# Attention weights of all units turned by VectorE and DRAM instead of TensorE, with both values products placed later

### What does this kernel compute?

```python
def diff_attention(q, k, v, lam):                       # B
    s = jnp.einsum('bhtqd,bhtkd->bhtqk', qblk, k) * scale
    p = jax.nn.softmax(s, axis=-1)
    w = p[:, :, 0] - lam * p[:, :, 1]
    return jnp.einsum('bhqk,bhke->bhqe', w, v)
...
def dilated_window_attention(q, k, v, dilation, half):  # C, for dilations 1, 4, 16
    s = jnp.where(valid, s, -1e30)
    p = jnp.exp(s - logsumexp(s))
...
    o_b = rms_norm(diff_attention(qb, kb, vb, lam), diff_norm_g) * (1.0 - lam_init)
    wts = jax.nn.softmax(jnp.stack(lses, axis=0), axis=0)
    o_c = jnp.einsum('gbhs,gbhsd->bhsd', wts, jnp.stack(outs, axis=0))
    y = jnp.stack([o_a * silu(a_g), o_b * silu(b_g), o_c * silu(c_g)], axis=2)
    z = jnp.einsum('bsgw,gwd->bsgd', y, w_branch)
    return x + (jnp.sum(jax.nn.sigmoid(merge) * z, axis=2)) @ w_out
```

### Which lines change?

All twelve units now go the way of units 4 to 7: a reciprocal on VectorE (`inverse`), a scaling on ScalarE (`scale`), for B a combination on VectorE, a 32x32 transpose on VectorE (`turn_32`), then six sends to DRAM and returns by the DMA queue of SP. TensorE's transposes (`turn_weights`), ScalarE's copies (`turned`) and VectorE's `weights` go. The two query blocks of a pair are now the even and odd rows of 256 queries (`query_block`), so the two units of a pair lie interleaved in its buffer and DRAM pieces are 256 elements long instead of 64; the mask for C is laid out to match. There is a third pair buffer. Both values products move: B's from ahead of `scores(5)` to behind `scores(7)` and four more filling steps; C's stays last. The sends and returns lie between the last weight loads of the group.

```diff
-VIA = list(range(4,8))
-BY_PE = [u for u in range(12) if u not in VIA]
-PAIRS = len(VIA) // 2
+UNITS = 12
+PAIRS = UNITS // 2
+PAIR_BUFFERS = 3
+ROWS_AHEAD = 2 * P + 1
 FILLERS = ["cg", "m0", "m1", "m2", "m3", "m4", "m5"]
 BY_DVE = ["ag", "bg", "cg"]
...
-def steps_of_weights():
-
-    return sum(2 if u in VIA else 3 for u in range(4)) + sum(1 for u in range(4, 12) if u not in VIA)
+def query_block(t, b):
+
+    first = 2 * P * (b // 2) + b % 2
+    return t[:, first:first + 2 * P - 1:2]
+
+
+def rows_past(b):
+
+    return 2 * P * (b // 2) + b % 2
 
 
...
+        pair_spare = sb("pair_spare", [P, 2, 2, S])
 
         proj = [bank("proj0"), bank("proj1")]
...
-            return t.rearrange("p n s -> p (n s)").rearrange("p (c k n j) -> p k c n j", c=4, k=QB, n=2)[:, :, :, n, :]
-
...
+            return t.rearrange("p n s -> p (n s)").rearrange("p (c k j n) -> p k c j n", c=4, k=QB, n=2)[:, :, :, :, n]
+
+        def by_pair(t):
+
+            return t.rearrange("p k s -> p (k s)").rearrange("p (m a e) -> p m a e", m=2, a=4)
+
+        def keys_of(t, k):
+
+            return t.rearrange("p k s -> p (k s)").rearrange("p (a k e) -> p a k e", a=8, k=QB)[:, :, k, :]
+
+        def in_eighths(t):
+
+            return t.rearrange("p (a e) -> p a e", a=8)
...
-            return group[:, 8:10, :] if m == 1 else w
...
+            return (w, pair_spare[:, 0, :, :], pair_spare[:, 1, :, :])[m % PAIR_BUFFERS]
...
             def send(G, m):
 
                 sp.wait_ge(*turned_32.at(G, 2 * m + 2))
-                sp.dma_start(turned_d[m, :, :, :].rearrange("x p j -> p x j"), pair_buffer(m)[:, :, :].rearrange("p n s -> p (n s)").rearrange(
-                    "p (x j) -> p x j", j=64)).then_inc(sent[m].sem, 16)
+                sp.dma_start(turned_d[m, :, :], pair_buffer(m)[:, :, :].rearrange("p n s -> p (n s)")).then_inc(sent[m].sem, 16)
...
             def bring(G, m):
...
-                u = VIA[2 * m]
-                if u == 4:
+                if m == 2:
                     sp.wait_ge(*c_parts.at(G, 1))
                     apart(sp)
+                if m == 4:
+                    sp.wait_ge(*out_done.at(G, 3))
+                    apart(sp)
                 sp.wait_ge(*sent[m].at(G, 16))
-                weights = paired(wt1 if u < 8 else wt)
+                weights = by_pair(wt1 if m in (2, 3) else wt)
                 for c in range(4):
-                    sp.dma_start(weights[32 * c:32 * c + 32, u % 4 // 2, :, :].rearrange("i k (a j) -> i (k a) j", j=64),
-                                 turned_d[m, QB * c:QB * c + QB, :, :].rearrange("x (a i) j -> i (x a) j", i=32)).then_inc(back.sem, 16)
+                    sp.dma_start(weights[32 * c:32 * c + 32, m % 2, :, :],
+                                 turned_d[m, :, :].rearrange("(a i) (c e) -> i c a e", a=4, c=4)[:, c, :, :]).then_inc((back_b if m < 2 else back_c).sem, 16)
...
                         unit(L, i * GU + (4 + j), arrival(4 + j)[0])
+                        if j == 13:
+                            send(L * NG + i, 0)
+                        if j == 14:
+                            bring(L * NG + i, 0)
+                            send(L * NG + i, 1)
+                            bring(L * NG + i, 1)
+                            send(L * NG + i, 2)
                         if j == 15:
-                            send(L * NG + i, 0)
-                    send(L * NG + i, 1)
-                    bring(L * NG + i, 0)
-                    bring(L * NG + i, 1)
+                            bring(L * NG + i, 2)
+                    send(L * NG + i, 3)
+                    bring(L * NG + i, 3)
+                    send(L * NG + i, 4)
+                    bring(L * NG + i, 4)
+                    send(L * NG + i, 5)
+                    bring(L * NG + i, 5)
                 for row in range(BRANCH_ROW + RAW, ROWS_LAYER):
                     sp.wait_ge(*split_done.at(L, row - RAW + 1))
...
                         src, k = (score[j % 2][:, :], 1.0) if j < 8 else (sneg[:, j % 2, :], -1.0)
                         act.activation(probs[:, j % 4, :], src, ACT.Exp, bias=negmax[:, j:j + 1], scale=k,
                                        accum_out=sums[:, j:j + 1]).then_inc(exp_done.sem, 1)
 
-                    def turned(u):
-                        act.wait_ge(*turn_done.at(G, BY_PE.index(u) + 1))
-                        if u == 8:
-                            act.wait_ge(*out_done.at(G, 3))
-                        part = wt[:, :, u * P:u * P + P] if u < 4 else paired(wt)[:, u % 4 // 2, :, u % 2 * P:u % 2 * P + P]
-                        act.activation(part, turn[u % 2][:, :].rearrange("p (k q) -> p k q", k=QB),
-                                       ACT.Copy).then_inc(wt_ready.sem, 1)
-
                     def scale(u):
 
                         j = 2 * u if u < 4 else u + 4
-                        act.wait_ge(*rs_ready.at(G, VIA.index(u) + 1))
+                        act.wait_ge(*rs_ready.at(G, u + 1))
                         act.activation(probs[:, j % 4, :], probs[:, j % 4, :], ACT.Copy, scale=rs[:, j:j + 1]).then_inc(scaled.sem, 1)
 
...
                     for u in range(4):
                         exp(2 * u + 2)
                         exp(2 * u + 3)
+                        scale(u)
                         if u == 0:
                             high_parts(1)
                             act.wait_ge(*out_done.at(G, 1))
                             act.activation(mbank[:, :], obank[:, :], ACT.Square).then_inc(sq_done.sem, 1)
                             act.activation(sq_high, obank[:, :], ACT.Square).then_inc(sq_high_done.sem, 1)
-                        turned(u)
-                        if u == 0:
                             copy_high(1)
                             tanh_gate(2, "cg")
                         if u == 1:
                             copy_low(1)
                         if u >= 2:
                             merge_gate(u - 2)
+                    scale(4)
+                    exp(10)
+                    scale(5)
+                    exp(11)
+                    scale(6)
+                    exp(12)
+                    scale(7)
+                    exp(13)
+                    merge_gate(2)
+                    scale(8)
+                    exp(14)
+                    scale(9)
+                    exp(15)
+                    scale(10)
+                    scale(11)
                     act.wait_ge(*out_done.at(G, 3))
                     act.activation(sqb[:, :], obank[:, :], ACT.Square).then_inc(sq_done.sem, 1)
                     act.wait_ge(*out_done.at(G, 2))
                     act.activation(sq_high, obank[:, :], ACT.Square).then_inc(sq_high_done.sem, 1)
-                    scale(4)
-                    exp(10)
-                    scale(5)
-                    exp(11)
-                    merge_gate(2)
-                    scale(6)
-                    exp(12)
-                    scale(7)
-                    exp(13)
+                    merge_gate(3)
                     act.wait_ge(*out_done.at(G, 2))
                     grp.did(act.activation(rr[:, 0, :], mbank[:, :], ACT.Ln, bias=cst[:, 0:1]))
                     act.wait_ge(*out_done.at(G, 4))
                     grp.did(act.activation(rr[:, 1, :], obank[:, :], ACT.Ln, bias=cst[:, 0:1]))
                     grp.last()
                     act.activation(rr[:, :, :], rr[:, :, :], ACT.Exp, scale=-0.5).then_inc(r_done.sem, 1)
-                    turned(8)
-                    turned(9)
-                    merge_gate(3)
-                    exp(14)
-                    exp(15)
-                    turned(10)
                     merge_gate(4)
-                    turned(11)
                     merge_gate(5)
                     grp.close()
...
-                        dve.wait_ge(*scaled.at(G, VIA.index(u) + 1))
+                        dve.wait_ge(*scaled.at(G, u + 1))
                         if u < 4:
-                            dve.wait_ge(*rs_ready.at(G, VIA.index(u) + 1))
+                            dve.wait_ge(*rs_ready.at(G, u + 1))
                             grp.did(dve.scalar_tensor_tensor(probs[:, j % 4, :], probs[:, (j + 1) % 4, :], rs[:, j + 1:j + 2], probs[:, j % 4, :],
                                                              ALU.mult, ALU.add))
                             grp.last()
-                        if u >= 2:
-                            dve.wait_ge(*w_free(G, u))
-                        dve.transpose(by_quarter(pair_buffer(VIA.index(u) // 2)[:, :, :], u % 2), probs[:, j % 4, :].rearrange("p (k c j) -> p k c j", k=QB, c=4)).then_inc(turned_32.sem, 1)
+                        if u % 2 == 0 and u // 2 >= PAIR_BUFFERS:
+                            dve.wait_ge(*sent[u // 2 - PAIR_BUFFERS].at(G, 16))
+                        dve.transpose(by_quarter(pair_buffer(u // 2)[:, :, :], u % 2), probs[:, j % 4, :].rearrange("p (k c j) -> p k c j", k=QB, c=4)).then_inc(turned_32.sem, 1)
 
```

(137 more changed lines are left out.)

### Where does the old version spend its time?

How to read it: one execution, slowest core, us unless ns; L and a number is a source line. 1 busy time by engine, 2 the same in 40 slices (tenths; PEclk the granted TensorE clock), 3 DMA queues, 4 the chain that set the end, 5 groups by cost and what they waited for, 6 DMA issues and landing times.

```text
span 1215.0 us, 17501 instructions
## 1 busy us (share of the span) xinstructions
PE 1193.5 (98%) x5764; PEld 975.3 (80%) x5764; DVE 701.6 (58%) x1077; ACT 442.5 (36%) x800; POOL 836.4 (69%) x598
## 2 busy tenths in 40 slices
PE   7999999999999999999999999999999999999997
PEld 5887888788878887788888778887888788777886
DVE  6676328632763375687558852484257434749853
ACT  6425523552354146100253463246314531450011
POOL 5787367737773877688849863976388548856881
PEclk9999999999999999999999999999999999999998
DMA  6333623453344335474234362526252615265621
GB/s 245 99 110 115 183 97 112 130 149 104 112 145 125 121 95 169 151 277 156 92 144 139 101 177 78 159 85 179 75 171 79 198 54 155 91 185 211 231 78 70
DMA packets 119950, 165.39 MB, mean 136 GB/s; under 512 B 73696, under 2 KB 77280, under 8 KB 119520
## 3 DMA queue, kind: packets, MB, share of 16 engines
q1 hardware_dynamic: 96960, 119.83, 30.9%
q10 hardware_dynamic: 22944, 44.98, 11.6%
HBM read 122.83 MB, written 25.17 MB: 122 GB/s over the span
## 4 chain that ended last, share of the span: by engine, by line
PE 94%; DVE 3%; issue 1%; DMA 0%; ACT 0%; POOLq 0%; ACTq 0%; POOL 0%; DVEq 0%
PE proj L1252 56%; PE proj L1356 10%; PE turn L1499 4%; PE score L1499 3%; PE score L1409 2%; PE mbank L1426 2%; PE obank L1426 2%; PE score L1410 2%; PE turn L1419 2%; PE mbank L1499 2%; PE obank L1499 2%; PE proj L1270 1%; PE obank L1445 1%; PE mbank L1244 1%; DVE yl L1163 1%
## 5 line engine op out<-in xcount | busy, mean ns | idle before, releaser
L501 POOL TENSOR_TENSOR wl<-raw_w,wh 128x512 fp32r<-128x512 f32 x352 | 504.9, 1455 | 31.7 <-POOL wh L492 31.7
L1252 PE MATMUL proj<-hh,wh 128*128 128x512 f32 x1016 | 400.8, 394 | 0.5 <-DVE big L1190 0.5
L492 POOL TENSOR_SCALAR wh<-raw_w 128x1024 fp32r<-128x1024 f32 x176 | 217.6, 1236 | 266.7 <-issue 94.1
L1252 PE MATMUL proj<-hh,wl 128*128 128x512 f32 x1016 | 396.4, 390 | 0.0
L1252 PE MATMUL proj<-hl,wh 128*128 128x512 f32 x1016 | 395.9, 390 | 0.0
L1252 PEld LDWEIGHTS proj<-hh,wh 128*128 128x128 f32 x1016 | 190.8, 188 | 40.3 <-issue 1.3
L1252 PEld LDWEIGHTS proj<-hh,wl 128*128 128x128 f32 x1016 | 190.7, 188 | 40.3
L1252 PEld LDWEIGHTS proj<-hl,wh 128*128 128x128 f32 x1016 | 190.9, 188 | 38.4
L612 ACT ACTIVATE six<-big 128x512 f32<-128x512 f32 x23 | 14.4, 626 | 194.2 <-DVE big L1190 194.2
L1001 DVE TENSOR_TENSOR group<-big,group 128x512 f32<-128x512 f32 x24 | 37.5, 1615 | 71.8 <-ACT big L709 71.4
L1041 DVE CUSTOM_DVE_ANT_0 six<-score,lmask 128x512 f32<-128x512 f32 x64 | 42.6, 683 | 57.5 <-PE score L1410 57.5
(11 more groups left out here) (246 smaller groups left out, 1948.7 us busy)
## 6 DMA issues: line engine op xcount, KB each, us to landing
raw_w<-weights SPq DMA_DIRECT2D x175, 512.0 KB, 3.3
gate_scratch<-gstage ACTq DMA_DIRECT2D x48, 256.0 KB, 2.4
six<-gate_scratch ACTq DMA_DIRECT2D x16, 768.0 KB, 4.8
big<-big ACTq DMA_DIRECT2D x64, 128.0 KB, 4.3
yh<-yh ACTq DMA_DIRECT2D x64, 128.0 KB, 2.4
big<-turn_scratch SPq DMA_DIRECT2D x64, 128.0 KB, 3.2
turn_scratch<-w SPq DMA_DIRECT2D x8, 512.0 KB, 4.2
turn_scratch<-group SPq DMA_DIRECT2D x8, 512.0 KB, 3.3
```

The lines of the kernel that those rows point to most:

```text
L492: pool.tensor_scalar(wh[:, slot, :, :], src, 1.0, 1.0, ALU.mult, ALU.mult).then_inc(pool_high.sem, 1)
L501: ins = pool.tensor_tensor(wl[:, slot, half, :], src[:, half, :], wh[:, slot, half, :].bitcast(F32), ALU.subtract)
L1252: last = pe.matmul(dst, a[:, slot, k, :], b[:, k, :], start=(k == 0 and a is wh and b is hh), stop=(k == KT - 1 and a is wl))
```

### How fast was the old version?

| what | value |
|---|---|
| time, median of 3 runs | 1217.0 us (1216.69 to 1217.02) |
| the profiled execution's own time | 1216.84 us |
| its span | 1215.0 us |
| granted TensorE clock, mean | 0.997 |
| PE busy | 1193.5 us, 98% |
| DVE busy | 701.6 us, 58% |
| ACT busy | 442.5 us, 36% |
| POOL busy | 836.4 us, 69% |
| PE share of the chain that ended last | 94% |
| DMA packets, bytes | 119950, 165.39 MB; 73696 under 512 B |

### What happened to the run time?

The edit cost 7.2% of the run time.

The kernel after the change takes 1304.0 us (median of six runs, 1298.7 to 1313.3) against 1217.0 us before: a ratio of 1.072, with a 95% interval of 1.070 to 1.074, or 87 us more.

The account below looks back on a forecast made before the run. TensorE was taken to bound the stage: 4.7 us of waits against 3.5 us saved loses 1.2 us per group, 9 to 10 us in all, giving 1226 us, between 1205 and 1244.

Parts of the forecast that it names:

- waits at the scores: TensorE waiting at its scores: 2.1 us, then 1.3 us and 1.3 us more, together 4.7 us per group against 3.5 saved.
- The transposes leave TensorE, 28 us: On TensorE: eight bursts of four transposes per group, 0.44 us each, leave its queue; 3.5 us per group, 28 us saved.
- Both values products come late enough for the transfers.: DMA transfers grow from two pairs to six, in longer pieces; both values products come late enough, so no wait was counted.
- The fourth pair of scores: Scores starting as the exponential's sums end: about 1.1 us later, TensorE could be 1 us earlier, so 2.1 us of wait.
- The loop per differential head: Loop between ScalarE and VectorE: about 5.6 us per head against TensorE's 4.3 us between two scores, combination counted at 1.35.
- The two further waits of 1.3 us: TensorE: 1.3 us at the next scores, 1.3 us where the dilated heads' scores meet the late VectorE.
- The scaling on ScalarE ahead of its squares: On ScalarE: a 0.73 us scaling ahead of the squares, helping make the scores about 1.1 us later.
- the short combination: On VectorE: combination at uncontended 0.75 us, ScalarE's scaling hidden, waits near 2 us per group, about 1205 us; faster: chance 0.27.

### Why was the prediction right about the side and wrong about the size?

**The main cause.** The change is 87 us slower because the six sends and returns of a group stand in one in-order queue, send, return, send, return, and each return waits there until its send has landed. The landing, 4.1 to 5.1 us in the median, and 1.7 us for issuing the return's four pieces are thus paid six times in a row, and C's values product waits 8.9 us per group for the last return, 71.3 us in all, and then runs 16.5 us longer, at a lower granted clock (0.72 in the mean in the second group, where it was 1.00 before). With nothing changed but the order, every send ahead of the return of the pair before it, the kernel takes 1218.2 us, that wait is 2.3 us and the product is back at its old length (29.2 us in all). That the volume is not the cause is shown by the same run, which moves the same 198.87 MB. The Trainium skill, "DMA: Bandwidth & Descriptors", section "Rules for kernel authors", has a DMA that reads what another wrote wait for the first one's completion before it is issued; the kernel keeps to that (in the second group each return goes out just behind its send's landing), and no run left the wait out. The runs show that the cost lies in what is queued behind it.

**The side was right by luck.** The forecast of 1226 us had the kernel slower by 9 us because of waits at the scores. With the queue reordered those waits stand as before (15.6 us) and the kernel, at 1218.2 us, is level with the one before (a ratio of 0.9999 to 1.0046). So the forecast's reason alone does not make it slower; what does is a term that the forecast put at nothing.

**The transposes leave TensorE, 28 us.** Right. The matmuls fell from 5764 to 5508, and the reordered kernel is level with the one before although it waits 15.6 us at the fourth pair of scores and loses some 13 us behind these waits.

**"Both values products come late enough for the transfers."** This is the step that failed: the prediction names only the number and the length of the pieces, and puts the transfers at nothing without a sum along the queue that issues them. For B's product it held nearly (1.8 us of wait in all), for C's it did not (71.3 us). Six times (send, landing 5, return 1.7) is 40 us from the first send; the queue ran from 235.3 to 276.5 in the second group, and TensorE was done with everything else at 269.4. The rows for that sum were there before the change, the landing of the sends on the page of the profile and the issue of eight return pieces in the timeline:

```profile
turn_scratch<-w SPq DMA_DIRECT2D x8, 512.0 KB, 4.2
turn_scratch<-group SPq DMA_DIRECT2D x8, 512.0 KB, 3.3
...
243.02 4.73 SPq L435 DMA_DIRECT2D big<-turn_scratch  x8
```

With a landing of 3.3 to 4.2 us and 2.4 us for each four pieces, six pairs one after the other come to an estimate of 34 to 40 us.

**The waits at the scores, 4.7 us per group.** Right in mechanism, smaller in size, and in fewer places. The fourth pair of scores waits 1.94 us (2.1 was forecast), at the same release: the end of the exponential's sum. The loop per differential head, forecast at 5.6 us against 4.3 us of TensorE's work, came out at 5.1 us from score to score where the clock held, because the combination took 0.78 us and not 1.35. The two further waits of 1.3 us came out, in the two groups where the clock held, as about 0.8 us up to the fifth pair and 0.4 us at the seventh. In the other six the clock fell behind the first wait, and the stretch from the fourth pair to the fifth took 6.1 us; behind it nothing more was lost, so a group lost about the same either way (1.7 and 1.6 us). With the sends ahead the score stage costs about what the transposes give, 1218 against 1217 us, where a loss of 9 us had been forecast.

**The scaling on ScalarE ahead of its squares.** The prediction had it make the fourth pair of scores late. Right as a cause: with B's scaling taken out and the sends ahead, the wait fell from 1.94 to 1.5 us and the kernel from 1218.2 to 1209.9 us. With B's scaling taken out alone the kernel stayed at 1302.8 us, because TensorE then only waits longer for the returns (77.8 us at the two products, against 73.1).

### What carries over to other kernels?

Where a stage goes through DRAM, walk the issuing queue in its order, one instruction at a time, and write beside each wait what is queued behind it; a return that waits for a landing should have the next send in front of it, not behind it. A unit's latency is counted once only if the queue lets the next unit pass, else it is multiplied by the number of units. And when an edit that shortens a busy stage moves nothing, look for the wait that grew by the same amount.

### What did the runs show of the hardware that was not expected?

The granted clock fell to its lower level of 1.2 GHz (0.51 as the mean of 3.4 us in the second group) behind a wait of only 1.94 us; so it did in six of the eight groups of the changed kernel, in three of eight with all sends ahead and in six of eight with the last send ahead, at the same length of wait, and behind none of the waits of about 1.5 us in the two kernels without B's scaling. The Trainium skill, "TensorE: Matmul & The Clock Gate", section "What's actually happening", gives the clock two states, 1.2 and 2.4 GHz; the traces agree (0.51 in that stretch, 1.00 behind it). That the same wait lowers the clock in one group and not in another was not explained here.

The combination of two 128x512 tiles on VectorE took 1348 ns in the mean before, 781 ns after, 811 ns with the sends ahead, and 1462 and 1362 ns in the two kernels without B's scaling (with and without the sends ahead), with the same shape. What goes with it can be read in the timelines. With the sends ahead and without B's scaling, GpSimd and VectorE in the second group:

```profile
216.02 2.35 POOL L376 TENSOR_TENSOR yh<-big,yh 64x1024 fp32r<-64x1024 f32 x1 [0.18 <-POOL yh L376]
216.85 2.07 DVE L1075 SCALAR_TENSOR_TENSOR six<-six,rs 128x512 f32<-128x512 f32 x1
```

The combination begins while GpSimd's instruction has 1.52 us left and takes 0.55 us more than that. Where no GpSimd instruction was under way as it began, it took 0.74 to 0.76 us. In the changed kernel the wait for ScalarE's scaling puts its start at 230.35, just behind the end of that GpSimd instruction, and it took 0.75 us: so the short combination, which the prediction took for the less likely case, came from where its start happened to fall. No run changed GpSimd's work to test this.
